# One input tile of the second output unit multiplied behind the last sum of attention values

**Profiler page.** One profiled execution on the slowest core, in us unless ns is written; L12 is line 12 of the kernel. 1 busy time (PEld: TensorE's weight loads), 2 busy tenths in 40 slices (PEclk: granted clock), 3 DMA queues, 4 the chain that ended last, 5 costly groups with the idle time before them and its releaser, 6 DMA issues.

```text
span 1551.7 us, 33898 instructions
## 1 busy us (share of the span) xinstructions
PE 1511.3 (97%) x14202; PEld 1432.1 (92%) x14202; DVE 994.2 (64%) x1674; ACT 710.3 (46%) x1280; POOL 832.2 (54%) x468
## 2 busy tenths in 40 slices
PE   7999999999999999999999999999999999999997
PEld 6889888899999999999998898878999999999996
DVE  7865445547848668586687654464487694766945
ACT  6621445535444344445555224464454444434453
POOL 4344111275866849577643441114659476684963
PEclk9999999999999999999999999999999999999998
DMA  6211011342241413322322110113423224141122
GB/s 205 82 43 43 16 57 42 53 130 82 83 136 53 135 59 96 96 68 99 114 70 69 43 43 16 58 45 70 128 77 108 84 82 136 54 137 55 55 82 86
DMA packets 45128, 123.81 MB, mean 80 GB/s; under 512 B 10992, under 2 KB 15856, under 8 KB 44720
## 3 DMA queue, kind: packets, MB, share of 16 engines
q1 hardware_dynamic: 44688, 119.86, 25.8%
q10 hardware_dynamic: 288, 1.78, 0.3%
HBM read 117.86 MB, written 3.76 MB: 78 GB/s over the span
## 4 chain that ended last, share of the span: by engine, by line
PE 78%; DVE 12%; POOL 4%; ACT 3%; issue 2%; DMA 0%; DVEq 0%; SPq 0%; ACTq 0%; POOLq 0%
PE psum_p L1820 38%; PE psum_t L1877 16%; PE psum_p L1893 6%; PE psum_t L1929 6%; POOL w_rest L811 3%; DVE conv_out L1350 2%; PE psum_p L2077 2%; PE psum_p L2057 2%; PE psum_t L2048 2%; PE psum_p L1856 2%; POOL w_rest L799 1%; PE psum_t L2041 1%; PE psum_t L1913 1%; PE psum_p L1913 1%; DVE mla_q L1380 1%
## 5 line engine op out<-in xcount | busy, mean ns | idle before, releaser
L1820 PE MATMUL psum_p<-hidden,w_high 128*128 128x272 f32 x3680 | 619.5, 290 | 5.5 <-POOL w_rest L799 4.1
L1820 PEld LDWEIGHTS psum_p<-hidden,w_high 128*128 128x128 f32 x3680 | 520.7, 188 | 10.5 <-POOL w_rest L799 6.0
L799 POOL TENSOR_TENSOR w_rest<-raw,w_high 128x1024 fp32r<-128x1024 f32 x110 | 268.6, 2445 | 392.3 <-ACT w_high L928 392.3
L1820 PE MATMUL psum_p<-hidden,w_rest 128*128 128x272 f32 x1840 | 380.4, 288 | 0.0
L1820 PEld LDWEIGHTS psum_p<-hidden,w_rest 128*128 128x128 f32 x1840 | 288.9, 188 | 0.0
L811 POOL TENSOR_TENSOR w_rest<-w_sums,w_high 128x512 fp32r<-128x512 f32 x128 | 208.0, 1650 | 93.2 <-DVE w_sums L1603 55.2
L928 ACT ACTIVATE w_high<-raw 128x1024 fp32r<-128x1024 f32 x112 | 117.9, 1055 | 149.4 <-PE psum_p L1820 105.3
L1877 PE MATMUL psum_t<-hidden_split_a,w_high 128*128 128x272 f32 x896 | 178.6, 290 | 2.1 <-issue 1.0
L1877 PE MATMUL psum_t<-hidden_split_b,w_high 128*128 128x272 f32 x896 | 177.0, 288 | 0.4 <-DVE hidden_split_b L1619 0.4
L1877 PEld LDWEIGHTS psum_t<-hidden_split_a,w_high 128*128 128x128 f32 x896 | 140.0, 188 | 5.8 <-issue 4.3
L1877 PEld LDWEIGHTS psum_t<-hidden_split_b,w_high 128*128 128x128 f32 x896 | 140.3, 188 | 0.8 <-DVE hidden_split_b L1619 0.8
(11 more groups left out here) (307 smaller groups left out, 2624.7 us busy)
## 6 DMA issues: line engine op xcount, KB each, us to landing
raw<-w_units SPq DMA_DIRECT2D x146, 512.0 KB, 3.6
raw_more<-w_units SPq DMA_DIRECT2D x64, 512.0 KB, 3.6
x<-x_t SPq DMA_DIRECT2D x8, 272.0 KB, 6.3
y_t<-y SPq DMA_DIRECT2D x8, 272.0 KB, 2.2
constants<-consts ACTq DMA_DIRECT2D x1, 1088.0 KB, 8.1
ple_in<-p_t SPq DMA_DIRECT2D x2, 544.0 KB
constants<-consts SPq DMA_DIRECT2D x1, 1088.0 KB, 5.3
constants<-consts ACTq DMA_DIRECT2D x1, 649.5 KB, 5.9
```

Source lines behind the costliest of these rows:

```text
L799: mark(pool.tensor_tensor(wlo_at(l, s, 2), raw_at(l, u), whi_at(l, s, 2).bitcast(F32), ALU.subtract), lo_done)
L1820: ins = pe.matmul(pp[:, 2 * b + h, 0:HALF], w(l, s, 2)[:, cols(k)], rhs[:, k, part, h * HALF:(h + 1) * HALF], start=(n == 0 and z == 0), s ...
```

**Old kernel.**

| what | value |
|---|---|
| median of 3 runs | 1553.38 us |
| the profiled execution: its own time, its span | 1553.49 us, 1551.7 us |
| TensorE matmul busy, in the span | 1511.3 us (97%) |
| VectorE, ScalarE, GpSimd busy | 994.2, 710.3, 832.2 us |
| TensorE's share of the chain that ended last | 78% |
| the output projection's split parts, L1913 | 192 matmuls, 4 parts for each of 2 units in 2 layers |

**Reference program.**

```python
hn = rmsnorm(x, norm_mix)
# one combined input projection hn @ w_in, split into the groups' inputs
# o_a: gated DeltaNet, o_b: sliding-window attention with sinks,
# o_c: multi-head latent attention, o_d: short gated convolution
x = x + jnp.concatenate([o_a, o_b, o_c, o_d], axis=-1) @ w_out
x = x + jnp.square(jax.nn.relu(rmsnorm(x, norm_mlp) @ mlp_w1)) @ mlp_w2
x = x + (pl @ ple_w_proj) * jax.nn.sigmoid(rmsnorm(x, norm_ple) @ ple_w_gate)
```

**Change tried.** The convolution's pair of tiles (6, 7) becomes two parts of one tile. Unit 0 multiplies both in the iteration in which it multiplied the pair. Unit 1 multiplies tile 6 where it multiplied the pair, and tile 7 one iteration later, behind the last sum of values and ahead of unit 0's tiles 4 and 5.

```diff
-OUT_TILES = ((2, 3), (0, 1), (6, 7), (4, 5))
+OUT_TILES = ((2, 3), (0, 1), (6,), (7,), (4, 5))
...
-            PART_IT + 1: [("out", 0, 0)], PART_IT + 2: [("out", 0, 1)], PART_IT + 3: [("out", 0, 2)],
+            PART_IT + 1: [("out", 0, 0)], PART_IT + 2: [("out", 0, 1)], PART_IT + 3: [("out", 0, 2), ("out", 0, 3)],
             N_TASKS: [("out", 1, 0)], N_TASKS + 1: [("out", 1, 1)], N_TASKS + 2: [("out", 1, 2)],
-            N_TASKS + 3: [("out", 0, 3), ("out", 1, 3)]}
+            N_TASKS + 3: [("out", 1, 3), ("out", 0, 4), ("out", 1, 4)]}
...
-                                            stop=(part == 3 and k == tiles[-1] and z == 2))
-                if part == 3:
+                                            stop=(part == len(OUT_TILES) - 1 and k == tiles[-1] and z == 2))
+                if part == len(OUT_TILES) - 1:
                     mark(ins, proj)
```

**Effect.** About level: a run takes 0.13% less time than it did.

The changed kernel takes 1551.8 us (median of 21 executions, 1550.22 to 1554.01; one more, of 2425.38 us at a mean granted clock of 0.557, is left out), against 1553.38 us before (22 executions of it now, 1551.98 to 1555.43). The ratio is 0.9987, 95% interval 0.9981 to 0.9993: a small gain of 0.07 to 0.19%, with 0.13%, or 2.0 us, as its middle. The profiled execution took 1552.0 us, its span is 1550.2 us.

The account below looks back on a forecast made before the run. The prediction took TensorE as the bound, busy 1511.3 of 1551.7 us; each layer's chain falls from 6.15 to 5.53 us, 1.24 us for two layers, giving 1552.1 us, range 1551.4 to 1553.1.

Parts of the forecast that it names:

- The six matmuls cover the wait: Behind each layer's last sum of values: unit 1's tile 7, 0.76 plus about 0.19 us, covers TensorE's 0.58 us idle time.
- The sum is 0.62 us a layer, 1.24 us in all: End of each layer's mixing stage: the chain through unit 1's last part shrinks from 6.15 to 5.53 us in each layer.
- No new wait for ScalarE's copy, with 0.6 us to spare: Ahead of the last sum: started 0.75 us sooner, near 302.51, it still follows ScalarE's copy of the turned probabilities, ending 301.88.
- What is gained is passed on: After the mixing stage: work hangs on TensorE, later POOL waits total only 2.1 us a layer; a part could be lost.
- The predicted time, 1552.1 us, with 1551.4 as the low end: Whole kernel: 1.24 us gained over two layers, 0.08%; range 1551.4 to 1553.1 us, chance of staying within 0.2% 0.96.
- The way to the slower side, 1554.0 us: Last sum meets its copy late, an extra start costs 0.2 us a layer, later weight loads as much; over 0.2% slower: 0.02.

**Why the prediction was right in its mechanism and short in its size.**

The main cause of the measured gain, about 1.3 of 2.0 us, is a TensorE wait that was filled. In each of the two layers, behind the last sum of attention values, TensorE stood idle for 0.58 us until VectorE had split that sum into the operands of the next matmuls. Six matmuls of a tile that was ready long before now run in that time, and the stretch is 5.50 us long instead of 6.15. Executions of every kernel here fall on three levels about 1.5 us apart. At the middle level, the changed kernel is 1.29, 1.46 and 1.15 us faster in three jobs.

- *The six matmuls cover the wait.* Right. They take 0.95 us, and VectorE is ready about 0.6 us after the sum. The profile after has no wait there in either layer. Moving the tile in the first layer alone gave 0.71 us at the middle level, in the second alone 0.58 us; 1.29 us together is what the whole change gave there.
- *The sum is 0.62 us a layer, 1.24 us in all.* Right as the size of this mechanism: 0.65 us in the profile in each layer, 1.15 to 1.46 us in the times of the middle level. The 0.03 us above the sum are the sum of values, which took 0.59 us and not 0.61, and rounding.
- *No new wait for ScalarE's copy, with 0.6 us to spare.* Right: the copy ended at 301.73, the sum started at 302.28, 0.55 us later. How near the edge lies was shown by putting both tiles behind the sum: then the sum waits 0.37 us for that copy in each layer, and 0.55 us of the gain is lost at the middle level.
- *What is gained is passed on.* Right: the changed kernel is 0.80 us ahead at 307 us (0.15 us of it from before anything was changed) and 0.82 us ahead at 732 us, though GpSimd bounds part of what lies between. The later waits for GpSimd, 2.1 us in the first layer and 2.0 us in the second, are as long as before within 0.1 us.
- *The predicted time, 1552.1 us, with 1551.4 as the low end.* Too high, and the range ended too soon below it. The median of the changed kernel's own executions, 1551.8 us, lies inside, but the ratio to before, 0.9987, makes 1553.38 into 1551.36 us, just under the low end, a gain of 2.0 us and not 1.24. The step that failed is the sum of 1.24 us taken for the whole difference of the times, with a range of only 0.7 us below it. A term was put at nothing without a reason: the ratio of all executions mixes the gain with the shares of the three levels, and these were not the same. The changed kernel was at its lowest level in 18 of 43 executions, the kernel before in 11 of 76; the highest was taken in 9 and 23. In mean steps that is 0.37 of a level, and 0.37 x 1.5 = 0.55 us. With 1.37 us for the mean of the nine level differences it makes 1.9 us, and the means show 2.11, 1.97 and 1.69 us. The 95% interval of the ratio, 1550.4 to 1552.3 us, is wide enough to hold the predicted 1552.1 us, so part of the excess over 1.24 us can be chance.
- *The way to the slower side, 1554.0 us.* It did not come. Its terms, 0.4 us in each of two layers, add up to 0.8 us and so to 1554.2 us, not 1554.0.

Whether the change itself makes the lowest level more frequent is open. Two sources of the levels are seen in the traces: a half-clock stretch behind a TensorE wait of 1.9 us in a gate stage (1.5 us), and first products that end late (25.07 instead of 23.23 us). For an effect of the change: the difference was seen in three jobs, and the wait in front of the half-clock stretch comes 0.65 or 1.3 us earlier with the change. The granted clock of whole executions points the same way. Of eight profiled executions it was 0.998 in the two without a half-clock stretch, 0.996 or 0.997 in the six with one; its mean is 0.9969 over 43 executions of the change and 0.9964 over 54 of the kernel before. Against it: the variants that fill the same waits in one or both layers were at the lowest level in only 9 of 44 executions, with a mean clock of 0.9965, and the last job of the change (4 of 11 against 3 of 21) is within chance. The late first products lie ahead of everything that was changed.

That the gain comes from an earlier start of the last sum is refuted: with tile 7 of unit 0 instead of unit 1 behind the sum, the sum followed its transposes 1.70 us later, as before the change, and the middle level was still 1.41 us under before.

**What to carry to other kernels.**

Where an engine that works in the order of the program waits for another to turn its last result into its next operand, look for work that was ready before and stands ahead of that result: moving just as much of it behind as the wait needs (0.95 us for 0.58 us) pays the wait and the dearer restart, and moving twice as much (both tiles) opened a wait of 0.37 us on the other side. Before a sum of a microsecond is compared with times, look at how the times of one kernel are spread: where they fall on levels, compare level with level, and let the range of the prediction hold a step of them.

**What the runs showed of the hardware.**

- A half-clock stretch of TensorE in the middle of saturated work. After a wait of 1.9 us for GpSimd, between stretches in which TensorE was busy throughout, the granted clock was at 1.2 GHz for part of the next 4 us (0.57 and 0.60 in the slices), which cost 1.5 us: 37.91 instead of 36.39 us for 288 matmuls. The same wait stands in both layers of all kernels. In the eight profiled executions, of the kernel before, the change and its variants, the low clock followed it in the first layer twice, in the second four times, and in two in neither layer. The Trainium skill, TensorE: Matmul & The Clock Gate, section What's actually happening, states that the gate's monitoring runs freely and does not start anew with a kernel; that would make the same wait count in one execution and not in another, which no run here isolates.
- The first products of the kernel can end 1.8 us late (25.07 against 23.23 us) with the same program, and are still as late at the end of the first layer's split parts (308.73 against 306.91). The order of transfers was the same. The late landing of an input tile does not decide it: with the same landing at 9.30 us, 66 matmuls took 8.56 us in one trace and 10.37 us in another. In the late ones six matmuls took 1.36 us for longer before they took 0.75 us; why is open.
- Six or twelve matmuls of 272 columns cost 0.19 or 0.20 us more behind the sums of values or a group of three small transposes (1.70 against 1.51 us for twelve, 0.95 against 0.75 for six), and 0.26 us more behind a wait (1.77). Behind a group of four whole transposes of 128 columns twelve took 1.51 us.
